# Input projection in three float32r passes, the next tile's rows turned a quarter earlier, and decode's turned keys copied by two engines

## What was changed

In `project` the weights and the turned rows are kept as a float32r copy (`w_high`, `h_high`) and the float32r rest (`w_low`, `h_low`). A product becomes three passes. The weights come block by block through the two `pn` buffers; ScalarE writes the high part, VectorE the low part, and the buffer's next block loads after that. Tile 0 loops over blocks outside and quarters inside, so that it can follow the blocks as they come. The turned rows are copied high by ScalarE and low by VectorE (`lower`). `turn_h` and `copy_h` of tile `t+1` move from behind quarter 3 to behind quarter 2 (after `turn_q`). In `decode` ScalarE copies the first half of a step's turned keys and VectorE the second half, with a semaphore each; `count_copies` works out which count of which semaphore stands for which unit.

```diff
@@ project: buffers
-        w_in = sb("w_in", [P, KD, N_IN])
+        w_high = sb("w_high", [P, KD, N_IN], F32R)
+        w_low = sb("w_low", [P, KD, N_IN], F32R)
-        hT = [sb(f"hT{p}", [P, KD, P]) for p in range(2)]
+        h_high = [sb(f"hT_high{p}", [P, KD, P], F32R) for p in range(2)]
+        h_low = [sb(f"hT_low{p}", [P, KD, P], F32R) for p in range(2)]
@@ project: SyncE
+            def load_w(k):
+                sp.dma_start(pn[k % 2][:], W_IN[k * P:(k + 1) * P, :]).then_inc(w_here[k % 2], 16)
...
                 if is_first(t):
-                    for k in range(KD):
-                        sp.dma_start(w_in[:, k, :], W_IN[k * P:(k + 1) * P, :]).then_inc(w_here, 16)
+                    for k in range(2):
+                        load_w(k)
+                elif isinstance(t, int) and t == 1:
+                    for k in range(2, KD):
+                        sp.wait_ge(w_low_done, k - 1)
+                        load_w(k)
@@ project: TensorE
+            def three(p, k, j):
+                out, cols = pP[:, j, 0:PROJ_W], slice(j * PROJ_W, (j + 1) * PROJ_W)
+                pe.matmul(out, h_high[p][:, k, :], w_high[:, k, cols], start=(k == 0), stop=False)
+                pe.matmul(out, h_high[p][:, k, :], w_low[:, k, cols], start=False, stop=False)
+                return pe.matmul(out, h_low[p][:, k, :], w_high[:, k, cols], start=False, stop=(k == KD - 1))
+
             def tile(t, p, i):
-                pe.wait_ge(hT_done, t + 1)
+                pe.wait_ge(h_low_done, t + 1)
+                if is_first(t):
+                    for k in range(KD):
+                        pe.wait_ge(w_low_done, k + 1)
+                        for j in range(PROJ_CHUNKS):
+                            ins = three(p, k, j)
+                            if k == KD - 1:
+                                ins.then_inc(proj_ps, 1)
                 for j in range(PROJ_CHUNKS):
                     if not is_first(t):
                         pe.wait_ge(pn_done, (t - 1) * PROJ_CHUNKS + j + 1)
-                    for k in range(KD):
-                        if is_first(t) and j == 0:
-                            pe.wait_ge(w_here, 16 * KD)
-                        ins = pe.matmul(pP[:, j, 0:PROJ_W], hT[p][:, k, :], w_in[:, k, j * PROJ_W:(j + 1) * PROJ_W],
-                                        start=(k == 0), stop=(k == KD - 1))
-                    ins.then_inc(proj_ps, 1)
+                        for k in range(KD):
+                            ins = three(p, k, j)
+                        ins.then_inc(proj_ps, 1)
                     if j == 1 and not is_first(t):
                         forget_sum(t - 1, 1 - p)
                     if j == 2 and not is_first(t):
                         turn_q(t - 1, 1 - p)
-                if not is_last(t):
-                    turn_h(t + 1, 1 - p)
+                    if j == 2 and not is_last(t):
+                        turn_h(t + 1, 1 - p)
@@ project: ScalarE (copy_h moves in the same way, and writes h_high)
+            for k in range(KD):
+                act.wait_ge(w_here[k % 2], 16 * (k // 2 + 1))
+                act.activation(w_high[:, k], pn[k % 2][:], ACT.Copy).then_inc(w_high_done, 1)
+            act.wait_ge(w_low_done, KD)
             tiles(act, tile)
@@ project: VectorE
+            def lower(t, p):
+                v.wait_ge(h_high_done, t + 1)
+                v.tensor_tensor(h_low[p][:].rearrange("p a b -> p (a b)"), pT[:].rearrange("p a b -> p (a b)"),
+                                h_high[p][:].rearrange("p a b -> p (a b)").bitcast(F32), ALU.subtract).then_inc(h_low_done, 1)
...
                     augment(t - 1)
                     copy_k(t - 1)
+                if not is_last(t):
+                    lower(t + 1, 1 - p)
                 v.wait_ge(pn_done, PROJ_CHUNKS * (t + 1))
...
             norm(0, 0, 0)
+            lower(0, 0)
+            for k in range(KD):
+                v.wait_ge(w_high_done, k + 1)
+                v.tensor_tensor(w_low[:, k], pn[k % 2][:], w_high[:, k].bitcast(F32), ALU.subtract).then_inc(w_low_done, 1)
             tiles(v, tile, ch, per)
@@ decode: which semaphore counts which unit
+        def count_copies():
+            place, by_act, by_v = {}, 1 + 4 * GROUPS_I, 0
+            for unit in range(by_act):
+                place[unit] = tr_copied, unit + 1
+            for n in range(STEPS + 1):
+                for j in range(4 if n < STEPS else 0):
+                    by_act, by_v = by_act + 1, by_v + 1
+                    place[unit_k(n, 0, j)] = tr_copied, by_act
+                    place[unit_k(n, 1, j)] = tr_copied_v, by_v
+                for u in range(2 if n else 0):
+                    by_act += 1
+                    place[unit_p(n - 1, u)] = tr_copied, by_act
+            return place
+        def copied(eng, unit):
+            eng.wait_ge(*place[unit])
@@ decode: TensorE (the waits of products and weigh change in the same way)
             def turn(unit, count, of, rows=P):
-                pe.wait_ge(tr_copied, unit - 1)
+                if unit > 1:
+                    copied(pe, unit - 2)
@@ decode: ScalarE
             for n in range(STEPS):
                 if n + 1 < STEPS:
-                    copy_all(n + 1, 0)
+                    copy_all(n + 1)
                 exps(n)
-                if n + 1 < STEPS:
-                    copy_all(n + 1, 1)
                 copy_p(n)
@@ decode: VectorE
+            def copy_keys(n):
+                rows = P if kind(n) == "b" else HD
+                for j in range(4):
+                    unit = unit_k(n, 1, j)
+                    v.wait_ge(tr_full, unit + 1)
+                    v.tensor_copy(kT[0:rows, 4 + j, :], tr[0:rows, unit % 2, :]).then_inc(tr_copied_v, 1)
...
             make_bias(0)
+            copy_keys(0)
...
                 peak(n)
+                if n + 1 < STEPS:
+                    copy_keys(n + 1)
                 for k in sums[0:1]:
                     decide(k)
```

More of the change, by code:

```diff
@@ L132, in project @@
         c_ps = pT[:, 0, 0:HEADS]
-        w_here = sem("w_here")
+        w_here = [sem(f"w_here{p}") for p in range(2)]
+        w_high_done = sem("w_high_done")
+        w_low_done = sem("w_low_done")
         consts_here = sem("consts_here")
@@ L141, in project @@
         hT_ps = sem("hT_ps")
-        hT_done = sem("hT_done")
+        h_high_done = sem("h_high_done")
+        h_low_done = sem("h_low_done")
         proj_ps = sem("proj_ps")
@@ L259, in turn_h @@
                 if not is_first(t):
-                    pe.wait_ge(hT_done, t)
+                    pe.wait_ge(h_low_done, t)
                 if not (isinstance(t, int) and t < 2):
@@ L337, in tile @@
                         copy_q(t - 1)
-                if not is_last(t):
-                    copy_h(t + 1, 1 - p)
+                    if j == 2 and not is_last(t):
+                        copy_h(t + 1, 1 - p)
                 act.wait_ge(az_done, t + 1)
@@ L353, in copy_h @@
                     act.wait_ge(proj_ps, (t - 1) * PROJ_CHUNKS)
-                act.activation(hT[p][:].rearrange("p a b -> p (a b)"), pT[:].rearrange("p a b -> p (a b)"),
-                               ACT.Copy).then_inc(hT_done, 1)
+                act.activation(h_high[p][:].rearrange("p a b -> p (a b)"), pT[:].rearrange("p a b -> p (a b)"),
+                               ACT.Copy).then_inc(h_high_done, 1)
             def copy_q(t):
@@ L1743, in decode @@
         tr_copied = sem("tr_copied")
+        tr_copied_v = sem("tr_copied_v")
         i_qk = sem("i_qk")
@@ L1784, in unit_p @@
             return unit_k(n + 1, 0, 0) + 8 + u if n + 1 < STEPS else unit_k(n, 0, 0) + 10 + u
+        def count_copies():
[11 more added lines that the diff above has]
+            return place
+        place = count_copies()
+        def copied(eng, unit):
+            eng.wait_ge(*place[unit])
         def slots(n):
@@ L1984, in products @@
             def products(n, u):
-                pe.wait_ge(tr_copied, unit_k(n, u, 3) + 1)
+                copied(pe, unit_k(n, u, 3))
                 q, rows = (q_b, P) if kind(n) == "b" else (q_a, HD)
@@ L2002, in weigh @@
                     at, off, step, w = (n - 16) // 2 % 4, 512 * (n % 2) + HD, P, HD
-                pe.wait_ge(tr_copied, unit_p(n, 1) + 1)
+                copied(pe, unit_p(n, 1))
                 pe.wait_ge(o_done, n)
@@ L2037, in _ @@
             pe.wait_ge(last, 6)
-            pe.wait_ge(tr_copied, unit_p(STEPS - 1, 1) + 1)
+            copied(pe, unit_p(STEPS - 1, 1))
             for x in range(6):
@@ L2080, in _, with copy_all @@
                     relu_i(G - 1)
-            def copy_all(n, u):
+            def copy_all(n):
                 for j in range(4):
-                    copy_keys(unit_k(n, u, j), 4 * u + j, P if kind(n) == "b" else HD)
+                    copy_keys(unit_k(n, 0, j), j, P if kind(n) == "b" else HD)
             def exps(n):
@@ L2104, in copy_p @@
                                    ACT.Copy).then_inc(tr_copied, 1)
```

(7 more changed lines are left out.)

2 lines of the change are left out of this document (1 added, 1 removed).

## The program it belongs to

```python
def mixer_inputs(h, w_in, b_forget, pos):                 # h: layer-normed rows, 1024 wide; w_in: 1024 x 2000
    qa, ka, va, qi, ki, wi, qb, kb, vb, fl = jnp.split(h @ w_in, _split_points(), axis=-1)
    qa, ka, qi, ki = (partial_rope(t) for t in (qa, ka, qi, ki))
    lf = jax.nn.log_sigmoid(fl + b_forget)                # log forget, 8 heads
    ...
# prompt: A = top-256 sparse attention chosen by an indexer, B = forgetting attention over all earlier positions
# sample: indexer scores over the cached keys, top-256, then A; and B over the cached [k; v] rows:
lg_past = einsum('bqgrd,bkgd->bgrqk', q, kv_past[:, :, 0]) * scale + bias_past
p = softmax(concatenate([lg_past, lg_new], -1))
o = einsum('bgrqk,bkgd->bqgrd', p[..., :past], kv_past[:, :, 1]) + ...
# then: mixed = [A; B] @ w_o, layer norm, SwiGLU feed-forward (1024 -> 2816 -> 1024), layer norm
```

## Baseline

| | before |
|---|---|
| median of 3 runs | 4882.49 us (4882.02 to 4884.57) |
| the profiled execution, own time | 4881.96 us |
| its span | 4880.3 us |
| mean granted TensorE clock | 0.915 |
| TensorE matmul busy | 4193.3 us (86%) |
| VectorE busy | 2684.0 us (55%) |
| ScalarE busy | 1770.7 us (36%) |
| GpSimd busy | 608.2 us (12%) |

### Profiler output for the unedited kernel

One profiled execution on the slowest core, in us unless ns is written; L12 is line 12 of the kernel. 1 busy time (PEld: TensorE's weight loads), 2 busy tenths in 40 slices (PEclk: granted clock), 3 DMA queues, 4 the chain that ended last, 5 costly groups with the idle time before them and its releaser, 6 DMA issues. The chain is left out here.

```text
span 4880.3 us, 62248 instructions
## 1 busy us (share of the span) xinstructions
PE 4193.3 (86%) x23550; PEld 3176.2 (65%) x23550; DVE 2684.0 (55%) x4986; ACT 1770.7 (36%) x2709; POOL 608.2 (12%) x695
## 2 busy tenths in 40 slices
PE   7999847777788787888887789797999999999997
PEld 3444424445555555555545544587999999999997
DVE  2222149989999999999423311463335353353533
ACT  2332223444444454544443344312323233233331
POOL 0212221100000000000076741000000000000000
PEclk9999957778888898899989888898999999999998
DMA  3322221000000000000086762344444544445442
GB/s 132 103 81 98 92 89 32 25 23 16 16 16 16 16 10 16 7 16 1 11 276 196 216 234 73 117 133 123 126 120 132 142 112 126 121 129 140 118 127 68
DMA packets 460724, 444.90 MB, mean 91 GB/s; under 512 B 26728, under 2 KB 405299, under 8 KB 460484
## 3 DMA queue, kind: packets, MB, share of 16 engines
q1 hardware_dynamic: 403396, 256.46, 18.5%
q0 software_dynamic: 57104, 185.42, 11.3%
HBM read 371.71 MB, written 69.95 MB: 90 GB/s over the span
## 5 line engine op out<-in xcount | busy, mean ns | idle before, releaser
L467 DVE TENSOR_SCALAR_CACHE_REDUCE at_relu<-at_scores,at_cand 128x272 f32<-128x272 f32 (+14 forms) x480 | 685.2, 1427 | 9.4
L1484 PE MATMUL ff_ps<-ff_h_high,ff_w_high 128*128 128x412 f32 x1760 | 619.6, 352 | 25.6 <-DVE ff_w_low L1578 25.6
L1485 PE MATMUL ff_ps<-ff_h_low,ff_w_high 128*128 128x412 f32 x1760 | 615.9, 350 | 0.0
L1486 PE MATMUL ff_ps<-ff_h_high,ff_w_low 128*128 128x412 f32 x1760 | 613.5, 349 | 0.0
L306 PE MATMUL pP<-w_in,hT 128*128 128x500 f32 x1088 | 469.0, 587 | 30.7 <-ACT hT L354 19.0
L1578 DVE TENSOR_TENSOR ff_w_low<-ff_w_raw,ff_w_high 128x2048 fp32r<-128x2048 f32 (+1 forms) x150 | 375.7, 2505 | 189.8 <-ACT ff_w_high L1533 189.7
L921 ACT ACTIVATE at_probs<-at_probs,at_nmax 128x144 f32<-128x144 f32 (+15 forms) x256 | 311.2, 1216 | 461.9 <-DVE at_nmax L1003 461.7
L1533 ACT ACTIVATE ff_w_high<-ff_w_raw 128x2048 fp32r<-128x2048 f32 (+1 forms) x150 | 311.7, 2078 | 360.2 <-PE ff_ps L1486 357.8
L934 ACT ACTIVATE at_pT_sb<-tr 128x512 f32<-128x512 f32 x544 | 304.6, 593 | 330.8 <-PE tr L807 330.2
L787 PE MATMUL S<-at_kbT,at_queries_b 73*128 73x512 f32 (+16 forms) x768 | 312.5, 549 | 116.3 <-DVE at_nmax L1003 65.3
L306 PEld LDWEIGHTS pP<-w_in,hT 128*128 128x128 f32 x1088 | 203.6, 191 | 262.8 <-issue 260.1
(11 more groups left out here) (318 smaller groups left out, 6624.1 us busy)
## 6 DMA issues: line engine op xcount, KB each, us to landing
ff_w_raw<-in_w_gate SPq DMA_DIRECT2D x110, 512.0 KB, 4.0
ff_w_raw<-in_w_up SPq DMA_DIRECT2D x110, 512.0 KB, 5.2
ff_w_raw<-in_w_down SPq DMA_DIRECT2D x80, 704.0 KB, 6.5
out_PN<-pn POOLq DMA_DIRECT2D x17, 1000.0 KB, 6.3
at_q_raw<-dram_QTA SPq DMA_DIRECT2D x124, 128.0 KB, 2.8
x_in<-in_x_rows SPq DMA_DIRECT2D x17, 512.0 KB, 4.0
dram_HN<-x_in POOLq DMA_DIRECT2D x17, 512.0 KB, 7.7
dram_QTA<-qaiT POOLq DMA_DIRECT2D x17, 512.0 KB, 5.5
```

The source lines that it names most:

```text
L467: return v.tensor_scalar(out, x, cand.bitcast(F32), 0.0, ALU.is_ge, ALU.add, accum_out=cnt)
L1484: pe.matmul(out, w_high[p][:, w], high, start=first, stop=False)
L1485: pe.matmul(out, w_high[p][:, w], low, start=False, stop=False)
L1486: return pe.matmul(out, w_low[p][:, w], high, start=False, stop=last)
```

## Timing with the edit

Change in run time: -2.3%.

The changed kernel takes 4773.7 us (median of 4 runs, 4770.7 to 4775.4) against 4883.5 of the kernel before beside it (4882.0 to 4887.6); the ratio is 0.9772, 95% interval 0.9761 to 0.9784. Forecast were 4770 us and a range of 4750 to 4802. The profiled execution took 4774.78 us, its span is 4773.0, 107.3 us less than before's.

The account below looks back on a forecast made before the run. TensorE was taken to bound the projection, GpSimd's gathers decode's first half. Passes 87.3 + early turning 18.0 - first tile 8 + decode 15.5 = 112.8 us, giving 4769.2, against the median 4770 us; range 4750 to 4802.

Parts of the forecast that it names:

- Passes: Projection: three float32r passes at 0.2223 us replace a float32 product of 0.838 us; 512 products after the first tile, 87.3 us.
- Early turning: Projection: TensorE's 1.20 us wait behind ScalarE's copy goes from each of 15 tile hand-overs; 18.0 us gained.
- a lost cover: Projection: without the last quarter hiding the turned rows' copy and subtraction, 2.3 us a tile would be lost.
- What is late next: Projection: operands keep 1.4 us slack, the key store 0.7; both fit, no new wait, period 26.3 us.
- held elsewhere: Projection loop: key store, row load or cumulative-sum operands come 2 to 4 us later; 15 to 45 us back; 15%.
- First tile: Projection start: splitting the weights block by block delays tile 1 to 67.3 instead of 60.71 us; loss 8 us.
- the pair of 10.6 us: Projection start: two weight blocks take 6.3 landing, 1.86 ScalarE copy, 2.24 VectorE and 0.2 signals.
- Decode: VectorE takes the second batch's four key copies; 17 fronts of steps 15 to 31 gain 15.3, together 15.5 us.
- decode gives nothing: Decode: the copies gain nothing, because the exponentials only stand elsewhere on the path; 4785 us; 9%.
- more than that: Gathers do not pace decode, 14 more steps at 0.9, 4757 us; or passes nearer 0.211 us, 4752; 9%.
- VectorE's copies stop GpSimd: Decode's gather-paced half: each copy stops GpSimd while it runs, losing 44 us; 4814 us; 6%.
- Slower by the clock: Projection: denser passes make the granted clock fall; all passes at half clock would give about 5110 us; 3%.

Follow-up runs that it names:

- the late turning: Changed kernel with the next tile's turning, on TensorE and ScalarE, put back behind the fourth quarter; 55.9 us more than the changed kernel.
- the early turning alone: Kernel before, float32 products and decode untouched, with only the next tile's turning and copy moved ahead of the fourth quarter; 24.6 us gained by the medians.
- the run with few gathers: Changed kernel with seven of eight forget-gate gathers left out of each of decode's first 16 steps; 21.4 us faster than the changed kernel.
- the gates ahead: Changed kernel with forget-gate gathers of decode's steps 4 and 5 issued in GpSimd's rest, later ones a step ahead; 4759.7 us against 4775.8.
- the run with three full quarters: Changed kernel with the projection's 2000 columns cut into 512, 512, 512 and 464 instead of four times 500; 4775.9 us.

## Review

### Why the prediction was right, point by point

It was right in the sum, 112.8 us against 109.8 by the medians and 107.2 in the profiled executions. In the projection, forecast at 97.3 us and measured at 95.9, four errors nearly cancelled, which was luck: passes 6.4 us too much, the early turning 4 too little, the first tile 4.6 too dear, and 3.5 us of late tiles that were not in the sum.

**Passes: mis-sized.** The mechanism held (three passes apart by one price, clock 1.00), but the price is 0.2264 to 0.2267 us, not 0.2223, and a product 0.680: 512 x (0.838 - 0.680) = 81 us instead of 87.3. The step that failed is the line between passes of two other stages: the fixed part of a pass in the projection is 4 to 5 ns larger than in the output mixing. Neither where the columns start nor how they are cut nor the DMA traffic accounts for it; why it is larger stays open. (The line's lower end was misread as well, 0.1864 for 0.1883 us at 412 columns; at 500 columns that moves the line by only 0.0002.) The bound, 512 columns at 0.2272, would have been the better value. The pass price by the rule that the prediction takes from the Trainium skill (TensorE: Matmul & The Clock Gate, section Back-to-back issue gap), 0.2108 us, is 0.016 below what was measured.

**Early turning: right place, somewhat too small.** Forecast were 18.0 us for 15 hand-overs; done alone it shortens a period by 1.46 us, 22 in 15 tiles. It took the marked wait (1.20) for the whole loss, though the earlier trace rows has 2.24 us from turn to product, and 0.8 to 0.9 of these are enough (1.37 of the 1.46; the other 0.09 was not located). The price that the prediction named for a lost cover, 2.3 us a tile, was right for the stall (2.45) and left out the clock: the late turning costs 4.0 us a tile. So the two edits of the projection are not a sum. Without the early turning the passes gain 621.01 - 583.44 = 37.6 us by the first load of attention, the early turning alone 22.8, both together 95.9.

**What is late next: nearly right.** The slack that was put at 0.7 us, the landing of the key store, is the one that broke three times, by up to 1.3 us; the tile that came 1.5 us late waited 1.3 us for the cumulative-sum operands, the slack put at 1.4. Periods of 26.64 and a mean of 26.80 stand against 26.3; the passes account for 0.4 of it, the late tiles for 0.16. The rival "held elsewhere" came about at this small size.

**First tile: wrong, 3.4 us instead of 8.** Tile 1 starts at 62.19, 1.5 us later than before, where the prediction named 65 to 69; its first ten passes then run 0.42 us apart (granted clock 0.50 from 62.10 to 66.30), which costs 1.9 us where 1.5 was added. The failed step is the pair of 10.6 us, worked out from 6.3 us to land 1000 KB, the median of a store of GpSimd's queue under the loop's traffic. The loads of SyncE's queue at the start land in 4.8 us, near the 4.5 of the prediction's own lower case (a loss of 2); which of direction, queue and traffic makes the difference, no run tells. The second pair's splitting begins at 27.59 us, the next two at 36.55 and 45.32, 8.9 apart, so the last block is split at 53.15 instead of 57.3. The turning of tile 1 took 1.09 us, not the 1.94 of the first tile that the sum used.

**Decode: right, 13.4 us against 15.5.** VectorE's copy takes 0.686 us (0.69 was taken); the waits of 0.78 and 1.28 became 0.22 and 0.24, and over the second half 19.9 us of waiting became 3.5; a step of the second half gains 0.79 us instead of 0.9. The rival by which decode gives nothing is out. That the first half gives nothing is confirmed by the end (both kernels reach step 15 as long after decode's first load, 386.47 and 386.18 us) and by the run with few gathers; the way there is another one than described: it gains up to step 9 and then waits. The rival "more than that", with a gain in the first half, needed the gathers out of the way, and the gates ahead show how much of that is to be had. The rival by which VectorE's copies stop GpSimd didn't happen: with 152 VectorE instructions in 100 us, 79 gathers took 75.75 us, 0.96 each, against 0.95 in the earlier trace rows, and the last one stands where it stood, 94.9 us earlier, while decode begins 93.6 earlier. The stop that the Trainium skill (SBUF — State Buffer, section SBUF: two separate sides) describes for two-port modes is not seen beside these copies out of PSUM; in which mode they run, no run here shows.

**Slower by the clock: not in the changed kernel**, whose projection ran at 1.00 from 100 to 400 us; but the late turning shows that the mechanism is there, and that it is the early turning which keeps it away.

### What to carry to other kernels

When a stage's products get cheaper, ask of every gap on TensorE what it does to the passes behind it: here a gap of 2.45 us cost 1.5 us more in passes at the lower clock, and an edit that closes the gap was worth 23 us beside float32 products and 58 beside float32r passes. Take a price from the nearest row of the same kind of work, and a transfer's time from one of the same direction and queue under the same traffic. Where a queue issues without a rest and paces a stage, look back for the one rest that it had: here work moved into a rest of 13.2 us brought the last gather 12.3 us forward and shortened decode by 9.1, while shortening another engine's steps only moved the waiting to the end of the half.

### What the runs showed of the hardware that was not expected

- The fixed part of a float32r pass differs between stages: 512 columns cost 0.2320 us in the projection (the run with three full quarters) and 0.2272 in the output mixing, at a granted clock of 1.00 in both.
- The length of a gap alone does not say whether the clock falls. In the changed kernel's first tile TensorE stood 2.74 us ahead of 40.75 us, and the twelve passes behind ran at a granted clock of 1.00, 0.23 us apart; it stood 2.28 us ahead of 49.52, and the next ones ran at 0.50 (1.2 GHz), 0.42 us apart. Its timeline and two windows:

```profile
40.75 0.49 PE L314 MATMUL pP<-w_high,hT_high 128*128 128x500 f32 x1 [2.74 <-DVE w_low L493]
...
49.52 0.79 PE L314 MATMUL pP<-w_high,hT_high 128*128 128x500 f32 x1 [2.28 <-DVE w_low L493]
```

```profile
40.75:43.50 2.75, 2.75 (x12) 2.18 (x12) 1.54 (x1) 1.18 (x1) 0.00 (x0) 1.00 0.66 204
49.52:52.00 2.48, 2.48 (x6) 2.06 (x7) 1.09 (x1) 1.36 (x1) 0.00 (x0) 0.50 0.02 7
```

- The copy of a 128x512 block out of PSUM costs VectorE 0.686 us and ScalarE 0.596, and GpSimd's gathers keep their 1.26 us beside either.
